# Tiles leave one to a merge, the next pass's first weights lead the queue, h is summed between two products

## The chip, the cores and the metric

The kernel runs on the 8 cores of one Trainium2 chip. Each core works on 4 of the 32 sequences and exchanges nothing with the others, but their transfers share the memory. The metric is the time of one execution on the device in microseconds (us), that of the slowest core; lower is better.

## The reference, cut to what matters

```python
mod = silu(c) @ ada_w + ada_b                       # shift, scale, gate
h = rmsnorm(x, norm_g) * (1 + scale) + shift        # (B, 2048, 1024)
z = h @ w_in + b_in                                 # 8192 columns, eight groups of 1024:
a_v, a_g, b_B, b_C, b_v, b_g, m_a, m_b = split_cols(z)
y_a = (trailing_means(a_v) - a_v) @ pool_w * pool_scale * silu(a_g)
y_b = b_B * dwconv3_causal(b_C * b_v) * silu(b_g)
merged = sigmoid(m_a) * (y_a @ w_out_a) + sigmoid(m_b) * (y_b @ w_out_b)
x = x + gate * (merged @ w_o)
return rmsnorm(x, final_g)
```

## The kernel before, in words

**Passes.** A core has 8192 positions and takes them in 8 passes of 1024. In a pass h lies transposed in SBUF (`hT`, one buffer for even and one for odd passes), and TensorE multiplies it chunk by chunk (128 output columns, 16 matmuls of 128x512) by weights that are fetched for every pass into `wreg`. Passes 0 and 1 work plainly, chunk after chunk. From pass 2 on (`FP = 2`, function `fast_pass`) two chunks form a set, and a set is made of seven half-size products p1 to p7 of 4 matmuls each (`product`, line 755); products p5, p6, p7 and p3 read sums and differences of h in place of h, S[:,0] to S[:,3], which VectorE writes once per pass (`h_sums` for the first three, `h_sum4` for the last). Pass 1 forms the matching sums of weights (`form`) and stores them in DRAM (`rec`), and passes 2 to 7 load whole sets from there (`load_set`, line 2142).

**A merge** is one eighth of the last part of a pass. In passes 0 and 1 merge j is four chunks of 16 matmuls on TensorE, in the order "oa" (y_a times a column block of w_out_a), "m_a" (logits), "ob" (y_b times w_out_b) and "m_b". Their results go round four PSUM buffers Z[0..3] (`Ring`): a chunk may start when the buffer's earlier owner has been read. ScalarE turns both logits into sigmoids (line 1086). VectorE multiplies oa by its sigmoid (line 1451, "the a product", which frees oa's buffer), ob by its own (line 1456, "the b product", which frees ob's) and adds the two into `mg` (line 1460).

**Columns of the next pass.** Between the merges VectorE scales a column block k of the next pass's transposed input (`scale_next`, line 1466, in two buffers `XF`, shown as sb_g) and ScalarE shifts it into `hT` (`shift_next`, line 1069). SyncE loads block k+2 (`load_columns`, sb_g<-xT, 512 KB) as soon as block k has been shifted. VectorE works in program order: a block that has not come holds up the next merge's products behind it.

**Queues.** SyncE issues the DMAs of its queue (q1) in program order and stands still at each wait. In passes 0 and 1 its list holds, merge by merge: the stores of the prepared w_o (`keep_wo`), the columns, the weights for two merges later that are read in kept form (`loads_for`, line 2003), `load_rows` (rows of the pass after next, for the sums of squares, sb_xt and sb_tb), `load_tile` (tiles of x, 512 KB each, to which this pass's output is added in the next pass, sb_xn), the stores of the formed weight sums (`store_sums`, line 2094) and the first sets of pass 2. GpSimd's queue (q0) casts weights from f32 (sb_wreg<-ws, line 1900); a slot of `wreg` may be overwritten when TensorE has used it and, in pass 0, when ScalarE's queue (q10) has stored it in kept form (`keep`, wb<-sb_wreg).

**The start of pass 2.** The first set's products run p1, p6, p2, p5, p7. p1 needs Z[0], which the a product of merge 7 frees; p5 writes into Z[2], which the b product of merge 7 frees; p6 needs ScalarE's copy of p1's half (line 1159, `s1`), p7 its read of p6's result (line 1180, `sq`); the next set's p1 needs that set's weights.

Of the kernel before, what the change touches and what calls it, by code (L numbers as in the profile page):

```python
# [157 lines left out]
def build_nc(nseq):  # L158
# [32 lines left out]
    with ExitStack() as st:  # L191
# [171 lines left out]
        def read_sem(key):  # L363
            return z_read[z_at(key)].sem
# [244 lines left out]
        def tensor(e):  # L609
# [142 lines left out]
            def product(ps, w, block, src, new):  # L752

                for k in range(4):
                    ins = e.matmul(ps, w[:, block, k, :], src[:, k, :], start=(new and k == 0), stop=(k == 3),  # L755
                                   skip_group_check=True)
                return ins
# [39 lines left out]
            def fast_pass(p):  # L797
# [28 lines left out]
                def p5(i):  # L826
                    if i >= 26:
                        e.wait_ge(*c12_out((p, i - 2)))
                    elif i >= 24:
                        e.wait_ge(*c12_out((p, (21, 23)[i - 24])))  # L830
                    elif i >= 3:
                        e.wait_ge(*c12_out((p, i - 3)))
                    elif p == FP:
                        e.wait_ge(*evicted(zr.of((2, 3, 2)[i])[-1]))
                    elif i == 1:
                        e.wait_ge(*o_read((p - 1, "a", 7)))
                    else:
                        e.wait_ge(*c12_out((p - 1, 30 if i == 0 else 31)))
                    product(side_bank(i), wset[slots_of[p, i]], 3, S[:, 0], True)

                def p7(i):
# [13 lines left out]
                for i in range(24):  # L855
                    n, r = divmod(i, 3)
                    p1(i)
                    if i == 0 and p > FP:
                        o_part(p - 1, "b", 7, 0)
                        o_part(p - 1, "b", 7, 1)  # L860
                    if i >= 2:
                        p3(i - 2)
                    if i >= 1:
                        p4(i - 1)
                    if n == 0 and r == 2:
                        tail_half(p - 1, 0, 0)
                    elif n == 1 and r == 0:
                        tail_half(p - 1, 0, 1)
                    elif n >= 1 and r >= 1:
                        tail_half(p - 1, n, r - 1)  # L870
                    p6(i)
                    if i == 0 and p > FP:
                        o_part(p - 1, "b", 7, 2)
                        o_part(p - 1, "b", 7, 3)
                    p2(i)
                    p5(i)
                    p7(i)
                for j in range(8):
                    i = 24 + j
# [408 lines left out]
        def vector(e):  # L1288
# [152 lines left out]
            def merge(p, j):  # L1441
                q = tr.slot["merge", p, j]
                ka, kb = ("o", p, "a", j), ("o", p, "b", j)
                if p == 1:
                    form(("M", j), ("z", 1, 48 + j), ("z", 1, 56 + j))
                e.wait_ge(*(mg_out((p, j - 2)) if j >= 2 else yb_out((p, 7))))
                for side in ("ba" if (p, j) == (0, 0) else "ab"):
                    if side == "a":
                        e.wait_ge(*evicted(("z", p, 48 + j)))
                        e.wait_ge(*ready(ka))  # L1450
                        e.tensor_tensor(out=V[q][:, 0:TP], in0=z_of(ka)[:], in1=T1[q][:],
                                        op=ALU.mult).then_inc(read_sem(ka), 1)
                    else:
                        e.wait_ge(*evicted(("z", p, 56 + j)))
                        e.wait_ge(*ready(kb))
                        e.tensor_tensor(out=T2[q][:], in0=z_of(kb)[:], in1=T2[q][:],
                                        op=ALU.mult).then_inc(read_sem(kb), 1)
                e.wait_ge(*evicted(ka))
                e.wait_ge(*evicted(kb))
                e.tensor_tensor(out=mg[:, j, :], in0=V[q][:, 0:TP], in1=T2[q][:], op=ALU.add).then_inc(mg_out.sem, 1)  # L1460
# [142 lines left out]
            for p in range(FP):  # L1603
                if p == 0:
                    conv(0, 0, ())
                    conv(0, 1, ())
                    fold(3)
                    conv(0, 2, ())
                for n, (side, g) in enumerate(pool_steps(p)):
                    if n == 7:  # L1610
                        square_row(p + 1)
                    chains = [(p, g, 0), (p, g, 1)] if side == "A" else []
                    if side == "A":
                        pool_value(p, g)
                    else:
                        pool_gate(p, g)
                    if fold_after(p, n) is not None:
                        fold(fold_after(p, n))
                    if conv_with(p, n) is not None:
                        conv(p, conv_with(p, n), chains)  # L1620
                    else:
                        for c in chains:
                            chain(*c)
                    if p == 0 and side == "A":
                        form(("A", g), None, None)
                    if p == 0 and n == 3:
                        gate()
                    if p > 0:
                        tail(p - 1, n)
                if p > 0:  # L1630
                    tail(p - 1, 8)
                    tail(p - 1, 9)
                for j in range(8):
                    if p == 1 and j == 7:
                        h_sums(FP)
                    merge(p, j)
                    for k in NEXT_OLD[p].get(j, ()):
                        scale_next(p + 1, k)
                    if p == 0 and j >= 2:
                        for k in {2: (0, 1), 7: (6, 7)}.get(j, (j - 1,)):  # L1640
                            scale_wo(0, k)
                    if new_seq(p) and j >= 4:
                        scale_wo(seq_of(p), 2 * j - 8)
                        scale_wo(seq_of(p), 2 * j - 7)
# [343 lines left out]
        def sync(e):  # L1988
# [239 lines left out]
            for p in range(FP):  # L2228
# [39 lines left out]
                for j in range(8):  # L2268
# [9 lines left out]
                    if j == 4 and p == 0:  # L2278
                        e.wait_ge(*ready(("fold", 0, 1)))
                        e.dma_start(out=fgbc[:], in_=bc_d[1:2, :].to_broadcast([128, 1024])).then_inc(fg_in.sem, 16)  # L2280
                    if j == 1:
                        load_rows(p + 2, 0)
                        if p == 0:
                            load_rows(2, 1)
                    if j == 2:
                        for t in range(4 if p == 0 else 3):
                            load_tile(p, t)
                    loads_for(merge_keys(p, j))
                    if p == 1:
                        store_sums(("M", j))  # L2290
                    if p == 1 and j == 5:
                        load_set(FP, 0)
                    if p == 1 and j == 7:
                        load_set(FP, 1)
            for p in passes:
                fast_pass(p)
            store_tile(LAST, 0)
# [74 lines left out]
```

## Time and profile before

| | |
|---|---|
| median of the 3 runs | 2370.9 us (2359.72, 2370.9 and 2623.84) |
| profiled execution | 2367.25 us; its slowest core's span 2365.7 us, fastest core's 2345.2 us |
| TensorE matmul | 2300.9 us busy, 97% of the span |
| VectorE, ScalarE, GpSimd | 1613.4, 1065.5 and 159.9 us busy |
| DMA | 441.19 MB, mean 186 GB/s |
| chain of waits | TensorE 88%, DMA 6%, VectorE 2% |

On the slowest core, core 7, pass 0's merges take about 221 to 346 us, pass 1 runs to 659 us with its merges from 539 us, and pass 2 starts there. A row of a timeline reads: start, duration, engine, line, operation, output<-inputs, shapes, count, and in brackets how long the engine was idle before it and what released it. TensorE is nearly always busy, so what can be had is read from the few brackets in its rows; the busy shares of the others tell little.

### The profile page before, as it was taken

The numbers are of one execution on the slowest core, as the hardware profiler recorded it, in microseconds if no ns is written. First come the engines' busy times: TensorE is split into PE (matmuls) and PEld (weight loads), VectorE is DVE, ScalarE is ACT, GpSimd is POOL, SyncE is SP. The second block draws the span as 40 slices with busy tenths as digits, with TensorE's granted clock in tenths as the row PEclk, the third lists the DMA queues.
The fourth block names the chain that finished last, engine by engine and source line by source line (L and its number), as shares of the span: only waits on it lengthen the run. The fifth ranks groups of instructions, "written<-read, shape, count | busy, mean of one in ns | idle before, by whom it ended". The sixth has DMA issues, their size and how long they took to land.

```text
span 2365.7 us, 34043 instructions; the slowest of 8 cores (2345.2 to 2365.7 us)
## 1 busy us (share of the span) xinstructions
PE 2300.9 (97%) x10792; PEld 1044.1 (44%) x10792; DVE 1613.4 (68%) x2014; ACT 1065.5 (45%) x1355; POOL 159.9 (7%) x218
## 2 busy tenths in 40 slices
PE   5999989998999999999999999999999999999998
PEld 2444434443444444444444444444444444444443
DVE  4666246774468875788557885688756886578835
ACT  4233133332255543566445654465445554355533
POOL 2111111110000000000000010000000000000000
PEclk9999999999999999999999999999999999999999
DMA  9799988999846665455645666466654656445552
GB/s 275 119 183 204 229 173 157 195 230 217 215 151 203 198 214 191 165 189 192 222 143 171 204 196 230 148 188 198 208 175 144 203 190 226 163 152 170 167 182 81
DMA packets 127916, 441.19 MB, mean 186 GB/s; under 512 B 15224, under 2 KB 15352, under 8 KB 127744
## 3 DMA queue, kind: packets, MB, share of 16 engines
q1 hardware_dynamic: 97792, 382.56, 51.9%
q0 software_dynamic: 19152, 37.23, 11.0%
q10 hardware_dynamic: 10800, 19.23, 2.7%
q8 instruction: 92, 1.51, 0.3%
q14 instruction: 80, 0.66, 0.1%
HBM read 402.76 MB, written 73.44 MB: 201 GB/s over the span
## 4 chain that ended last, share of the span: by engine, by line
PE 88%; DMA 6%; DVE 2%; issue 1%; SPq 1%; ACT 1%; DVEq 0%; ACTq 0%; POOL 0%; POOLq 0%
PE ps_z L755 47%; PE ps_z L614 18%; PE ps_z L777 13%; PE ps_z L793 7%; PE ps_z L662 2%; DMA sb_g<-xT 1%; DMA sb_wreg<-ws 1%; SPq L2227 1%; DMA sb_wreg<-adaw 1%; DMA sb_wreg<-wb 1%; DMA wb<-sb_wreg 1%; DMA rec<-sb_wreg 1%; DMA rs<-sb_stat 1%; DMA sb_wreg<-rec 0%; DVE sb_t L1690 0%
## 5 line engine op out<-in xcount | busy, mean ns | idle before, releaser
L755 PE MATMUL ps_z<-sb_sreg,sb_wreg 128*128 128x512 f16 x3072 | 756.0, 379 | 0.9 <-ACT ps_z L1159 0.9
L755 PE MATMUL ps_z<-sb_hT,sb_wreg 128*128 128x512 f16 x2304 | 591.0, 379 | 4.4 <-DMA sb_wreg<-rec 2.4
L755 PEld LDWEIGHTS ps_z<-sb_sreg,sb_wreg 128*128 128x128 f16 x3072 | 299.9, 98 | 364.6 <-issue 5.7
L614 PE MATMUL ps_z<-sb_hT,sb_wreg 128*128 128x512 f16 x1856 | 407.8, 379 | 2.7 <-DVE sb_wreg L1352 1.1
L755 PEld LDWEIGHTS ps_z<-sb_hT,sb_wreg 128*128 128x128 f16 x2304 | 224.5, 98 | 279.2 <-issue 10.3
L614 PEld LDWEIGHTS ps_z<-sb_hT,sb_wreg 128*128 128x128 f16 x1856 | 181.4, 98 | 221.3 <-issue 3.6
L1202 ACT ACTIVATE sb_t<-ps_z,sb_cvec 128x1024 f32<-128x1024 f32 x144 | 160.3, 1113 | 182.6 <-PE ps_z L755 182.4
L1159 ACT ACTIVATE ps_z<-ps_z 128x512 f32<-128x512 f32 x192 | 111.8, 582 | 159.6 <-PE ps_z L755 159.2
L777 PE MATMUL ps_z<-sb_yb,sb_wreg 128*128 128x512 bf16 x768 | 181.2, 379 | 1.7 <-DVE sb_yb L1701 1.7
L793 PE MATMUL ps_z<-sb_wo,sb_mg 128*128 128x512 bf16 x768 | 181.4, 379 | 0.8 <-DVE sb_xn L1670 0.7
L777 PE MATMUL ps_z<-sb_ya,sb_wreg 128*128 128x512 bf16 x768 | 181.4, 379 | 0.0
L1936 POOL TENSOR_TENSOR sb_nwt<-sb_nwt,sb_mhalf 128x1 f32<-128x1 f32 x62 | 65.3, 1053 | 1691.4 <-DVE sb_nwt L1484 1580.7
L1660 DVE TENSOR_TENSOR sb_t<-ps_z,sb_t 128x1024 f32<-128x1024 f32 x96 | 117.4, 1223 | 27.1 <-PE ps_z L777 27.1
L1690 DVE SCALAR_TENSOR_TENSOR sb_t<-sb_v,sb_cvec,sb_t 128x1024 f32<-128x1024 f32 x96 | 122.9, 1281 | 13.2 <-ACT sb_t L1206 7.8
L1649 DVE TENSOR_TENSOR sb_t<-ps_z,sb_t 128x512 f32<-128x512 f32 x48 | 33.1, 689 | 122.2 <-ACT sb_t L1185 122.2
L777 PEld LDWEIGHTS ps_z<-sb_yb,sb_wreg 128*128 128x128 bf16 x768 | 74.7, 98 | 93.6 <-issue 4.3
L793 PEld LDWEIGHTS ps_z<-sb_wo,sb_mg 128*128 128x128 bf16 x768 | 74.6, 98 | 93.0 <-issue 4.0
L777 PEld LDWEIGHTS ps_z<-sb_ya,sb_wreg 128*128 128x128 bf16 x768 | 75.1, 98 | 90.6
L1466 DVE SCALAR_TENSOR_TENSOR sb_g<-sb_g,sb_Asc,sb_sb 128x1024 f32<-128x1024 f32 x56 | 71.0, 1280 | 62.8 <-DMA sb_g<-xT 61.0
L1900 POOL DMA_DIRECT2D sb_wreg<-ws x116 | 62.2, 540 | 451.6 <-DMA rec<-sb_wreg 134.6
L1069 ACT ACTIVATE sb_hT<-sb_g,sb_mod 128x1024 f16<-128x1024 f32 x56 | 62.9, 1140 | 66.0 <-DVE sb_g L1466 65.8
L1086 ACT ACTIVATE sb_t<-ps_z,sb_cvec 128x1024 f32<-128x1024 f32 x32 | 35.4, 1110 | 114.9 <-PE ps_z L614 114.9
(201 smaller groups left out, 2474.5 us busy)
## 6 DMA issues: line engine op xcount, KB each, us to landing
sb_wreg<-rec SPq DMA_DIRECT2D x192, 896.0 KB, 4.8
sb_xn<-x SPq DMA_DIRECT2D x60, 512.0 KB, 5.6
sb_wreg<-ws POOLq DMA_DIRECT2D x116, 256.0 KB, 10.3
y<-sb_xn SPq DMA_DIRECT2D x57, 512.0 KB, 6.5
sb_g<-xT SPq DMA_DIRECT2D x56, 512.0 KB, 6.1
sb_wreg<-wb SPq DMA_DIRECT2D x112, 256.0 KB, 3.1
sb_xt<-x SPq DMA_DIRECT2D x47, 512.0 KB, 6.3
rec<-sb_wreg ACTq DMA_DIRECT2D x56, 256.0 KB, 8.2
```

What stands on the lines that cost most here:

```text
L614: ins = e.matmul(ps[:, s * 512:(s + 1) * 512], w[:, k, :], src[:, k, s * 512:(s + 1) * 512], start=(k == 0), stop=(k == 7))
L755: ins = e.matmul(ps, w[:, block, k, :], src[:, k, :], start=(new and k == 0), stop=(k == 3), skip_group_check=True)
L777: ins = e.matmul(ps[:, s * 512:(s + 1) * 512], w[:, k, :], src[:, k, s * 512:(s + 1) * 512], start=(k == 0), stop=(k == 7))
L793: ins = e.matmul(Z[3][:, 512:1024], mg[:, k, t * 128:(t + 1) * 128], wo[:, k, h * 512:(h + 1) * 512], start=(k == 0), stop=(k == 7))
L1069: e.activation(out=hT[p % 2][:, k, :], in_=XF[k % 2][:], func=AF.Identity, scale=1.0, bias=mod[:, k, b:b + 1]).then_inc(h_out.sem, 1)
L1159: e.activation(out=pair_of(i)[:, 0:512], in_=pair_of(i)[:, 512:1024], func=AF.Copy).then_inc(s1_out.sem, 1)
L1202: e.activation(out=dst, in_=pair_of(i)[:], func=func, bias=bias, scale=1.0).then_inc(c1_read.sem, 1)
L1466: e.scalar_tensor_tensor(out=XF[k % 2][:], in0=XF[k % 2][:], scalar=Asc[:, k, b:b + 1], in1=rb[:, 0:1024], op0=ALU.mult, op1=ALU.mult).the ...
L1660: e.tensor_tensor(out=t[:], in0=Z[3 if side == "a" else 1][:], in1=t[:], op=ALU.mult).then_inc(o_read.sem, 1)
L1690: e.scalar_tensor_tensor(out=t[:], in0=v[:, i:TP + i], scalar=c_cw(n, i), in1=t[:], op0=ALU.mult, op1=ALU.add).then_inc(taps_out.sem, 1)
L1900: e.dma_start(out=w_as_kept(n), in_=ws_d[place[weight_of(stream[n])]]).then_inc(w_cast[n % NSLOT].sem, 16)
L1936: e.tensor_tensor(out=nwt[:, 17 + 8 * (t % 2):18 + 8 * (t % 2)], in0=s, in1=mhalf[:, 0:1], op=ALU.pow).then_inc(y_rs.sem, 1)
```

## The change

- In the merges of passes 0 and 1 SyncE no longer issues `load_rows(p + 2, 0)` (and in pass 0 `load_rows(2, 1)`) in merge 1 and all tiles in merge 2. A tile goes out in each of merges 3 to 6 (pass 1: 3 to 5), behind that merge's weights; the rows follow in merges 6 and 7.
- `load_set(FP, 1)`, the second set of pass 2, is issued at the head of merge 7 of pass 1 and not at its end, ahead of the store of the last formed sums.
- `h_sums(FP)` runs on VectorE between the a and the b product of pass 1's merge 7, not before that merge.
- On TensorE the first set of pass 2 runs p5 ahead of p6. For the first set of every later pass the order stays; a wait for S[:,0] is added there which the earlier wait for all three sums covers.

```diff
@@ p5, in tensor's fast_pass @@
                     else:
                         e.wait_ge(*c12_out((p - 1, 30 if i == 0 else 31)))
+                    if i == 0:
+                        e.wait_ge(*s_out((p, 1)))
                     product(side_bank(i), wset[slots_of[p, i]], 3, S[:, 0], True)
@@ the loop over sets @@
+                    if i == 0 and p == FP:
+                        p5(i)
                     p6(i)
...
                     p2(i)
-                    p5(i)
+                    if i > 0 or p > FP:
+                        p5(i)
                     p7(i)
@@ merge, in vector, behind the a product @@
+                        if p == 1 and j == 7:
+                            h_sums(FP)
...
                 for j in range(8):
-                    if p == 1 and j == 7:
-                        h_sums(FP)
                     merge(p, j)
@@ the merges in sync @@
-                    if j == 1:
+                    if p == 1 and j == 7:
+                        load_set(FP, 1)
+                    loads_for(merge_keys(p, j))
+                    if 3 <= j < (7 if p == 0 else 6):
+                        load_tile(p, j - 3)
+                    if j == 6:
                         load_rows(p + 2, 0)
-                        if p == 0:
-                            load_rows(2, 1)
-                    if j == 2:
-                        for t in range(4 if p == 0 else 3):
-                            load_tile(p, t)
-                    loads_for(merge_keys(p, j))
+                    if p == 0 and j == 7:
+                        load_rows(2, 1)
                     if p == 1:
                         store_sums(("M", j))
                     if p == 1 and j == 5:
                         load_set(FP, 0)
-                    if p == 1 and j == 7:
-                        load_set(FP, 1)
```

SyncE, merges 0 to 6 of pass 0, before. wob<-sb_wo is `keep_wo`, sb_g<-xT the columns, sb_xn<-x and sb_wreg<-x the tiles.

```order
L2036 DMA sb_xt<-x 128x1024
L2036 DMA sb_tb<-x 128x1024
L2081 DMA wob<-sb_wo 128x1024
L2070 DMA sb_xn<-x 128x1024 x3
L2070 DMA sb_wreg<-x 128x1024
L2081 DMA wob<-sb_wo 128x1024
L2044 DMA sb_g<-xT 128x1024 x2
L2081 DMA wob<-sb_wo 128x1024
L2044 DMA sb_g<-xT 128x1024
L2280 DMA sb_fgbc<-bcv 128x1024
```

The same place now, up to the first weights of pass 1:

```order
L2086 DMA wob<-sb_wo 128x1024 x5
L2049 DMA sb_g<-xT 128x1024 x2
L2075 DMA sb_xn<-x 128x1024
L2086 DMA wob<-sb_wo 128x1024
L2049 DMA sb_g<-xT 128x1024
L2285 DMA sb_fgbc<-bcv 128x1024
L2075 DMA sb_xn<-x 128x1024
L2086 DMA wob<-sb_wo 128x1024
L2049 DMA sb_g<-xT 128x1024 x2
L2075 DMA sb_xn<-x 128x1024
L2086 DMA wob<-sb_wo 128x1024
L2049 DMA sb_g<-xT 128x1024
```

Six transfers of 512 KB that stood ahead of the first columns now stand behind them, one between each pair of column loads.

VectorE, merge 7 of pass 1, before: the sums of h (128x2048), the four of `form`, the a product, the b product, their sum.

```order
L1466 SCALAR_TENSOR_TENSOR sb_g<-sb_g,sb_Asc,sb_sb 128x1024 x2
L1577 TENSOR_TENSOR sb_sreg<-sb_hT 128x2048
L1579 TENSOR_TENSOR sb_sreg<-sb_sreg,sb_hT 128x2048
L1580 TENSOR_TENSOR sb_sreg<-sb_hT 128x2048
L1305 TENSOR_TENSOR sb_u<-sb_wreg 128x512
L1306 TENSOR_TENSOR sb_u<-sb_wreg 128x512
L1309 TENSOR_TENSOR sb_u<-sb_wreg,sb_u 128x512
L1312 TENSOR_TENSOR sb_u<-sb_wreg,sb_u 128x512
L1451 TENSOR_TENSOR sb_v<-ps_z,sb_t_1 128x1024
L1456 TENSOR_TENSOR sb_t_1<-ps_z,sb_t_1 128x1024
L1460 TENSOR_TENSOR sb_mg<-sb_v,sb_t_1 128x1024
```

And now:

```order
L1473 SCALAR_TENSOR_TENSOR sb_g<-sb_g,sb_Asc,sb_sb 128x1024 x2
L1310 TENSOR_TENSOR sb_u<-sb_wreg 128x512
L1311 TENSOR_TENSOR sb_u<-sb_wreg 128x512
L1314 TENSOR_TENSOR sb_u<-sb_wreg,sb_u 128x512
L1317 TENSOR_TENSOR sb_u<-sb_wreg,sb_u 128x512
L1456 TENSOR_TENSOR sb_v<-ps_z,sb_t_1 128x1024
L1584 TENSOR_TENSOR sb_sreg<-sb_hT 128x2048
L1586 TENSOR_TENSOR sb_sreg<-sb_sreg,sb_hT 128x2048
L1587 TENSOR_TENSOR sb_sreg<-sb_hT 128x2048
L1463 TENSOR_TENSOR sb_t_1<-ps_z,sb_t_1 128x1024
L1467 TENSOR_TENSOR sb_mg<-sb_v,sb_t_1 128x1024
```

`form` and the a product stand ahead of the three sums, the b product still behind them.

## Rows read from the trace of the kernel before

**Rows 1.** Cores: span and mean granted clock of four of the eight
```profile
core 0: 2358.9 us, clock 0.996
core 1: 2365.6 us, clock 0.995
...
core 6: 2360.2 us, clock 0.995
core 7: 2365.7 us, clock 0.995
```

**Rows 2.** Core 7, TensorE's waits: total us, times, longest
```profile
PE ps_z L614 <- DVE sb_v L1451: 8.8, 1, 8.8
PE ps_z L614 <- DMA sb_wreg<-wb: 7.1, 1, 7.1
...
PE ps_z L614 <- DMA sb_wreg<-ws: 2.9, 3, 1.7
```

**Rows 3.** Core 7, TensorE's timeline, pass 0, first chunk of merge 5
```profile
302.36 5.33 PE L614 MATMUL ps_z<-sb_ya,sb_wreg 128*128 128x512 bf16 x16 [8.76 <-DVE sb_v L1451]
```

**Rows 4.** Core 7, VectorE's timeline, the column block behind merge 3
```profile
297.18 1.28 DVE L1466 SCALAR_TENSOR_TENSOR sb_g<-sb_g,sb_Asc,sb_sb 128x1024 f32<-128x1024 f32 x1 [13.40 <-DMA sb_g<-xT]
```

**Rows 5.** Core 7, SyncE's issues, pass 0, merges 2 and 3
```profile
248.47 11.43 SPq L2070 DMA_DIRECT2D sb_xn<-x  x3
...
272.58 1.55 SPq L2044 DMA_DIRECT2D sb_g<-xT  x2
```

**Rows 6.** Core 7, DMA issues of 260 to 280 us, last column: median us to landing
```profile
sb_wreg<-ws POOLq DMA_DIRECT2D x4, 256.0 KB, 14.7
sb_g<-xT SPq DMA_DIRECT2D x2, 512.0 KB, 25.1
```

**Rows 7.** Core 7, DMA issues of 300 to 320 us
```profile
sb_g<-xT SPq DMA_DIRECT2D x3, 512.0 KB, 10.3
```

**Rows 8.** Core 7, GpSimd's timeline, the first weights of merge 5
```profile
283.05 1.06 POOL L1900 DMA_DIRECT2D sb_wreg<-ws  x2 [13.65 <-DMA wb<-sb_wreg]
```

**Rows 9.** Core 7, DMA issues of 283 to 284.5 us: those weights
```profile
sb_wreg<-ws POOLq DMA_DIRECT2D x2, 256.0 KB, 10.9
```

**Rows 10.** Core 7, TensorE's timeline, last chunk of pass 1, start of pass 2
```profile
655.73 3.62 PE L614 MATMUL ps_z<-sb_hT,sb_wreg 128*128 128x512 f16 x16
660.57 1.02 PE L755 MATMUL ps_z<-sb_hT,sb_wreg 128*128 128x512 f16 x4 [1.22 <-DVE sb_v L1451]
662.52 1.02 PE L755 MATMUL ps_z<-sb_sreg,sb_wreg 128*128 128x512 f16 x4 [0.93 <-ACT ps_z L1159]
...
668.55 1.89 PE L755 MATMUL ps_z<-sb_hT,sb_wreg 128*128 128x512 f16 x8 [2.41 <-DMA sb_wreg<-rec]
```

**Rows 11.** Core 7, VectorE's timeline, merge 7 of pass 1
```profile
653.96 1.23 DVE L1577 TENSOR_TENSOR sb_sreg<-sb_hT 128x2048 f16<-128x2048 f16 x1 [2.04 <-ACT sb_hT L1069]
...
659.10 1.22 DVE L1451 TENSOR_TENSOR sb_v<-ps_z,sb_t 128x1024 f32<-128x1024 f32 x1
660.78 1.23 DVE L1456 TENSOR_TENSOR sb_t<-ps_z,sb_t 128x1024 f32<-128x1024 f32 x1 [0.47 <-ACT sb_t L1086]
```

**Rows 12.** Core 7, ScalarE's timeline, `sq` of pass 2's first set
```profile
663.81 0.69 ACT L1180 ACTIVATE sb_u<-ps_z,sb_bfold 128x512 f32<-128x512 f32 x1 [1.54 <-DMA rec<-sb_u]
```

**Rows 13.** Core 7, SyncE's issues, the end of pass 1
```profile
638.66 20.92 SPq L2094 DMA_DIRECT2D rec<-sb_u  x2
660.18 16.15 SPq L2142 DMA_DIRECT2D sb_wreg<-rec  x4
```

**Rows 14.** Core 7, SyncE's issues, pass 1, weights of merge 2
```profile
554.88 1.52 SPq L2003 DMA_DIRECT2D sb_wreg<-wb  x2
```

**Rows 15.** TensorE's waits on cores 0, 1 and 6, in this order
```profile
PE ps_z L614 <- DVE sb_v L1451: 0.4, 1, 0.4
...
PE ps_z L614 <- DVE sb_v L1451: 8.5, 1, 8.5
...
PE ps_z L614 <- DVE sb_v L1451: 3.0, 1, 3.0
```

## The prediction

> **What bounds the kernel now.** I read the page first: TensorE is busy for 97% of the span and carries 88% of the chain of waits, so only its idle spots can give time back, and no other engine's load matters. Then the list of cores [rows 1]: the spans differ by up to 20 us, so a gain counts only as far as the core that ends last has it. Then TensorE's waits on core 7, the slowest [rows 2]. Outside the opening three of them are worth naming. One of 8.8 us waits for a product of VectorE in pass 0's merges. One of 7.1 us waits for merge weights of pass 1. Three of 2.9 us together wait for cast weights early in pass 0's merges. A few more stand where pass 2 starts [rows 10]. All of them together are under 25 us.
>
> **Part 1, tiles and rows move behind the columns.** The 8.76 us of [rows 3] are not VectorE's work. VectorE stood for 13.40 us in front of a column block [rows 4]. That block was issued at 272.58 us [rows 5] and came some 25 us later [rows 6]. The reader is to see what stands ahead of it in SyncE's queue: three tiles that were issued from 248.47 us on [rows 5], a fourth, and two loads of rows before them, 3 MB in all. Once that is through, the same kind of load takes 10.3 us [rows 7]. The change takes all 3 MB from ahead of the first columns. From the issue to VectorE's need there were 297.18 - 13.40 - 272.58 = 11.2 us, and of the 13.40 us of waiting 13.40 - 8.76 = 4.6 us did not reach TensorE, since the four PSUM buffers cover that much. So a column may take 11.2 + 4.6 = 15.8 us without a cost, and 10.3 fits. The stall goes: 8.76 us. The 16 matmuls behind it took 5.33 us against 3.62 for 16 at full speed [rows 3, 10], another 1.71. Sum on core 7: 10.5 us. Cores 1, 6 and 0 have the same wait with 8.5, 3.0 and 0.4 us [rows 15].
>
> What is late next: the weights of merge 5. They were issued at 283.05 us [rows 8], behind a store of ScalarE's queue, and took 10.9 us [rows 9], so they were there at 293.95, hidden by the stall. Without it TensorE asks for them at 302.36 - 8.76 = 293.6. That costs 0.35 us by this trace; if they take the 14.7 us of [rows 6], as next to a full queue of SyncE, it is 4.2 us. I take 0.35, because the store ahead of them also gets a lighter queue, and keep 4.2 for the range.
>
> The 2.9 us of waits for cast weights [rows 2] fall in 249 to 259 us. The tiles go out at 248.47 at the earliest [rows 5], behind older work of the same queue, and that queue needed until some 25 us after 272.58 to get through [rows 6]. So in 249 to 259 us it was moving its older transfers, which the change leaves. I book nothing; the bounds are 2.9 us gained and, from [rows 6], some 4 us lost if a later merge's weights run beside a tile. The Trainium skill, DMA: Bandwidth & Descriptors, section Queues, rings and completion order, lets an engine consume one queue's descriptors in their order and take turns between queues. By that rule the waits of 2.9 us stay whole, where the rows alone would also allow the gain.
>
> The moved transfers have time. The tiles are first used in pass 1, over 40 us after merge 6 begins. The first rows of pass 2 go out near 335 us and are wanted by ScalarE at about 347; even one that takes 15 us is covered, because TensorE can run four chunks of 3.45 us ahead. In pass 1 the rows go out near 639 us for a use at 670. Cost nothing; were the cover gone, it would be the few us by which a load exceeds its 12.
>
> **Part 2, pass 1's merges.** The 7.1 us for merge 2's weights stay. They were issued at 554.88 us [rows 14], held back by a small round trip through DRAM and queued behind three output tiles of 512 KB. The change moves only what was issued later than that. Bounds: 0, and 7.1 gained if the load of rows right behind it competed after all.
>
> **Part 3, the start of pass 2.** The second set now leaves at the head of merge 7. Before, SyncE was held from 638.66 for 20.9 us by the store of the last sums, and the set went out at 660.18 [rows 13] and kept TensorE for 2.41 us [rows 10]. Its conditions are met when merge 6 has left TensorE, near 645.5 us. Even 15 us to land is early for a use at 666, so the wait goes.
>
> The a product moves from 659.10 [rows 11] to about 654.3 us: `form` fits into the 2.04 us in which VectorE waited for ScalarE. So p1 starts right behind the last chunk, at 660.57 - 1.22 = 659.35. But p5, now second, writes the buffer that the b product frees. The b product waits for the last sigmoid, which waits for TensorE's last chunk, so it stays at 660.78 [rows 11]. It ends at 662.0, and with the 0.25 us between a product's end and TensorE's start (659.10 + 1.22 against 660.57) p5 starts at 662.26. That is no earlier than p6 started before, 662.52. Then come p5, p6, p2, each 0.86 to 0.9 us. p7 waits for `sq`, 0.69 us [rows 12] behind p6's end at 664.0, and starts at 665.1. Its end is 666.0, where before it was 668.55 - 2.41 = 666.14. So moving the sums and p5 gives 0.1 us, on every core; with p6 left first, p7 would end about 0.9 us sooner by the same steps. The next set's p4 then waits some 0.3 us for ScalarE, where the 2.41 had hidden it. Part 3 is worth 2.41 + 0.1 - 0.3 = 2.2 us on cores that waited for the set and nothing on the others. In passes 3 to 7 the added wait is met by the time p6 has run: nothing.
>
> **The sum.** Core 7: 2365.7 - 10.5 + 0.35 - 2.2 = 2353.4. Core 1, without part 3: 2365.6 - 8.5 + 0.35 = 2357.5 or less. Core 6: 2360.2 - 3.0 = 2357.2. Core 0: 2358.9 - 0.4 = 2358.5, and it becomes the last. The other four ended at 2357.9 us or earlier and lose nothing. The span falls from 2365.7 to 2358.5, by 7.2 us, though core 7 gains 12.3. Against the profiled execution's own 2367.25 us that is 2360.0. The median of the runs is 3.7 us above the profiled one and the lowest 7.5 us below it, so runs of the new kernel may well lie between 2352 and 2364.
>
> **Rivals.**
> *A, the stall changes its place.* With the 8.76 us gone, the cast weights are the next to be late, and the tiles now run beside the loads of merges 5 to 7. For it: 14.7 us against 10.9 [rows 6, 9], and only 0.35 us of play. Against it: core 0 hardly stalled and got these weights. At 4.2 us for merge 5 and again for merge 7, core 0 ends at 2358.5 + 8.4 = 2366.9, the time is 2363 to 2369, no gain. The Trainium skill, same page and section, has the turns between queues go packet by packet. By that rule a queue of SyncE that never runs dry slows GpSimd's weights in all of merges 3 to 6, which is this rival's time; [rows 6] with its 14.7 us agrees, and [rows 9] less so.
> *B, slower.* In merges 4, 5 and 6 each column now stands behind a tile, in merge 4 and 5 also behind the 512 KB of final_g or a second column. It decides at 15.8 us from issue to landing; above that each us is one of TensorE's, three times. At 20 us it is 4.2 x 3 = 12.6 us, and core 0 ends at 2371, the time is near 2373. For it: 25.1 us behind 3 MB. Against it: at most 1 MB stands ahead now, and 10.3 us were measured with about that much [rows 7].
> *C, more.* Pass 1's 7.1 us go too, because less traffic of all cores meets there: core 0 ends near 2351 and the time is 2348 to 2354.
> *D, nothing at all*, since p5's early place and its wait eat what the sums give: this holds for part 3's 0.1 us but cannot touch part 1.
>
> **How the numbers follow.** Forecast, a gain of 4 to 12 us: 0.60. A with D, within 4 us of before: 0.22. B, slower by 4 to 15: 0.07. C, a gain over 12: 0.11. The time is 2360. Its range adds the scatter of the runs: 2348 below, which leaves out part of C, and 2370 above, which leaves out B and part of A. None of these cases reaches 2%, or 47 us, which is about what a measurement of this kernel can tell from no change. So within 2% has 0.98, and 0.01 is left on either side for what no row shows.
>
> **What would show it.** In the new profile: no wait of TensorE for the a product in pass 0, and columns that land in 8 to 13 us; a wait of under 1 us for merge 5's weights (A: over 3). The 7 us in pass 1's merge 2 still there on cores 0, 6 and 7. Pass 2's p1 without idle time, about 2 us idle in front of p5 and released by the b product, none in front of the next set's p1. Core 0 or 6 last. It is wrong if core 7 keeps a column wait, or if the slowest core has a weight wait in merges 5 to 7 that it did not have.

## The result and the profile after

| | before | changed |
|---|---|---|
| median of 13 runs each | 2369.8 us | 2360.2 us (2348.4 to 2800.2) |
| ratio to before [95%] | | 0.9932 [0.9906, 0.9958] |
| profiled execution, slowest span | 2367.25, 2365.7 us | 2348.57, 2347.0 us |
| TensorE matmul | 2300.9 us, 97% | 2299.1 us, 98% |

The kernel is 0.7% faster, 16 us by the ratio. The median of all 13 runs also holds executions in which a die ran at a lower clock, and the ratios in this document leave such executions out. The nine others that the record lists for the changed kernel have a median of 2349.9 us: six took 2348.4 to 2354.1 us, the profiled one among them, and three took 2359.7 to 2360.4. In each of those three the two cores of one pair end last (2358.1 and 2351.2, 2358.6 and 2355.5, 2357.5 and 2358.8 us), with a granted clock of 0.995 to 0.997. That looks like a stall that came back on one pair; they left no trace, so it is not shown, and "none" and "0" for the changed kernel below are those of one execution. The forecast of 2360.0 meets the reported median and misses the profiled execution by 11.4 us.

The list of cores, changed kernel (span, mean granted clock), against [rows 1]:

```profile
core 0: 2339.7 us, clock 0.999
core 1: 2345.4 us, clock 0.999
core 2: 2341.1 us, clock 0.997
core 3: 2347.0 us, clock 0.998
core 4: 2341.1 us, clock 0.998
core 5: 2345.8 us, clock 0.999
core 6: 2340.7 us, clock 0.999
core 7: 2345.2 us, clock 0.999
```

All eight now lie within 7.3 us, where before it was 20.5. Core 0, which the prediction had gaining 0.4 us, gained 19.2; where from is told below.

Core 7, TensorE's waits (total us, times, longest), against [rows 2]:

```profile
PE ps_z L614 <- DMA sb_wreg<-ws: 4.9, 5, 1.7
...
PE ps_z L755 <- DVE sb_t L1463: 2.0, 1, 2.0
```

The rows for the a product and for wb weights are gone, here and on every other core. The ws waits of this core stayed (1.7 of the 4.9 lie in the opening). New is one wait of 2.0 for the b product.

Core 7, TensorE's timeline: the first chunk of merge 5 of pass 0 (against [rows 3]), then the start of pass 2 (against [rows 10]):

```profile
295.87 3.62 PE L614 MATMUL ps_z<-sb_ya,sb_wreg 128*128 128x512 bf16 x16
...
637.75 3.62 PE L614 MATMUL ps_z<-sb_hT,sb_wreg 128*128 128x512 f16 x16
641.20 1.03 PE L755 MATMUL ps_z<-sb_hT,sb_wreg 128*128 128x512 f16 x4
644.28 1.89 PE L755 MATMUL ps_z<-sb_sreg,sb_wreg 128*128 128x512 f16 x8 [2.05 <-DVE sb_t L1463]
...
647.95 2.12 PE L755 MATMUL ps_z<-sb_hT,sb_wreg 128*128 128x512 f16 x8
```

The chunk has no bracket and 3.62 us in place of 5.33. Pass 2's p1 follows the last chunk without a gap, p5 and p6 (x8) start 3.08 us later, and no bracket names `rec`.

Core 7, VectorE's timeline, against [rows 4] and [rows 11]:

```profile
299.94 2.48 DVE L1473 SCALAR_TENSOR_TENSOR sb_g<-sb_g,sb_Asc,sb_sb 128x1024 f32<-128x1024 f32 x2
...
639.96 1.22 DVE L1587 TENSOR_TENSOR sb_sreg<-sb_hT 128x2048 f16<-128x2048 f16 x1
642.80 1.22 DVE L1463 TENSOR_TENSOR sb_t<-ps_z,sb_t 128x1024 f32<-128x1024 f32 x1 [1.63 <-ACT sb_t L1091]
```

No wait for a column, and the sums end 1.6 us before the b product has its sigmoid, so they hold nobody up.

Core 7, DMA issues of 302.5 to 317 us and of 283.2 to 284.5 us (median us to landing), against [rows 6] and [rows 9]:

```profile
sb_g<-xT SPq DMA_DIRECT2D x3, 512.0 KB, 9.6
...
sb_wreg<-ws POOLq DMA_DIRECT2D x2, 256.0 KB, 6.3
```

Columns land in 9.6 us; over 285 to 320 us the medians of the eight cores are 7.4 to 10.3, where 25.1 had been one. Merge 5's weights, issued at 283.3, were there at about 290 and wanted at 295.87.

**Where the unforeseen part came from.** Merge 2 of pass 1 needs its weights 8 chunks of 3.45, or 27.6 us, after merge 0 begins. SyncE issues them behind the store of the row factors (`rs`), their load back (`sb_sb<-rs`) and three output tiles. Before, core 7: SyncE's queue, the landing of those weights, and TensorE's first chunks of merges 0 and 2:

```profile
522.67 16.97 SPq L2003 DMA_DIRECT2D sb_wreg<-wb  x3
...
540.67 1.19 SPq L2048 DMA_DIRECT2D rs<-sb_stat  x1
552.64 0.32 SPq L2051 DMA_DIRECT2D sb_sb<-rs  x1
```

```profile
sb_wreg<-wb SPq DMA_DIRECT2D x1, 256.0 KB, 18.7
```

```profile
538.89 3.62 PE L614 MATMUL ps_z<-sb_ya,sb_wreg 128*128 128x512 bf16 x16
...
573.78 6.14 PE L614 MATMUL ps_z<-sb_ya,sb_wreg 128*128 128x512 bf16 x16 [7.10 <-DMA sb_wreg<-wb]
```

The weights went out at 554.88 [rows 14], 16.0 us into merge 0, and took 18.7: 34.7 against 27.6 is the wait of 7.1. The chunk behind it took 6.14 us for 3.62, so that stall cost 9.6 us and not 7.1. The same in the changed kernel, core 7, where merge 0 begins at 530.69:

```profile
531.47 1.00 SPq L2053 DMA_DIRECT2D rs<-sb_stat  x1
539.53 0.32 SPq L2056 DMA_DIRECT2D sb_sb<-rs  x1
...
542.22 1.95 SPq L2008 DMA_DIRECT2D sb_wreg<-wb  x2
```

```profile
sb_wreg<-wb SPq DMA_DIRECT2D x1, 256.0 KB, 13.0
```

Issue 11.5 us into merge 0 and 13.0 to land make 24.5, with 3.1 to spare. Three things got shorter: `rs` leaves 0.8 us after merge 0's start instead of 1.8, the round trip takes 8.1 us instead of 12.0, the landing 13.0 instead of 18.7. None of these instructions was moved. Core 7's round trip is the shortest of the eight. Over all eight cores the means are: issue 15.3 us into merge 0 before and 12.6 now, landing 15.4 and 12.5. Their sum goes from 30.7 to 25.1 us, and the need of 27.6 lies between. What shortened them is the question of the experiments.

Core 7's sum with it: 8.76 + 1.71 (column stall and its slow matmuls) + 7.10 + 2.52 (wb stall and its own) + 2.41 + 0.1 - 0.3 = 22.3 us, less 2.3 us by which this core came later to merge 5 than before (295.87 against 302.36 - 8.76 = 293.60), is 20.0; its span fell by 20.5.

Core 0 gained 19.2 us though it hardly had a column stall. Two of its rows before, TensorE in pass 0's merge 1 and in pass 1's merge 2:

```profile
247.95 6.45 PE L614 MATMUL ps_z<-sb_yb,sb_wreg 128*128 128x512 bf16 x16 [3.27 <-DMA sb_wreg<-ws]
...
569.46 6.12 PE L614 MATMUL ps_z<-sb_ya,sb_wreg 128*128 128x512 bf16 x16 [6.10 <-DMA sb_wreg<-wb]
```

Neither is there now. The second is 6.10 + 2.50 = 8.6 us. The first, with two shorter waits for cast weights behind it, is 4.5 us of waiting and 2.8 of slow matmuls, 7.3 in all. Another 2.6 us were ahead of merge 1 already, where the change moves nothing. Summed over the cores the cast-weight waits of 240 to 275 us are 17.8 us before, 13.9 now, and 7.1 to 22.9 in the experiments below, on other cores each time; core 0 has 0 to 8.0 us of them in the kernels with pass 0's new order. So about half of core 0's gain is scatter between two executions.

### The profile page after: what moved, and what is told of

Its sections match the earlier page's. It is cut to its first block, busy times and chain, and to the rows that moved or that the text cites. A ratio compares the mean times of both kernels' runs of the same rounds, so it can differ in the third digit from the quotient of the medians.

```text
span 2347.0 us, 34049 instructions; the slowest of 8 cores (2339.7 to 2347.0 us)
## 1 busy us (share of the span) xinstructions
PE 2299.1 (98%) x10792; PEld 1044.4 (44%) x10792; DVE 1613.9 (69%) x2014; ACT 1065.6 (45%) x1355; POOL 158.6 (7%) x218
## 4 chain that ended last, share of the span: by engine, by line
PE 93%; DMA 2%; DVE 2%; SPq 1%; issue 1%; ACT 1%; DVEq 0%; ACTq 0%; POOLq 0%
PE ps_z L755 48%; PE ps_z L614 22%; PE ps_z L777 14%; PE ps_z L793 7%; PE ps_z L662 2%; DMA sb_xn<-adaw 1%; SPq L2232 1%; DMA sb_wreg<-ws 1%; DMA rec<-sb_wreg 1%; PE ps_z L696 0%; PE ps_z L646 0%; SPq L2228 0%; DVE sb_yb L1706 0%; DVE sb_t L1695 0%; DVE sb_xn L1675 0%
## 5 line engine op out<-in xcount | busy, mean ns | idle before, releaser
L1665 DVE TENSOR_TENSOR sb_t<-ps_z,sb_t 128x1024 f32<-128x1024 f32 x96 | 117.4, 1223 | 27.6 <-PE ps_z L777 27.6
```

Source lines behind the costliest of these rows:

```text
L1665: e.tensor_tensor(out=t[:], in0=Z[3 if side == "a" else 1][:], in1=t[:], op=ALU.mult).then_inc(o_read.sem, 1)
```

## The experiments

The kernels were timed in groups, each with the kernel before beside it, and each ratio is to that. W is the sum, over the 8 cores of one profiled execution, of TensorE's waits for wb weights in pass 1. Before it is 39.5 us, some 31.1 in merge 2 and 8.5 in merge 4 (cores 1, 3 and 4), whose weights stood behind the three tiles of merge 2. After it is 0.

| kernel | ratio to before [95%] | waits for the a product, pass 0 | W, us |
|---|---|---|---|
| changed | 0.9932 [0.9906, 0.9958] | none | 0 |
| pass 0 only | 0.9937 [0.9915, 0.9959] | none | 24.0 |
| pass 1 only | 0.9996 [0.9981, 1.0011] | all cores, 1.1 to 14.0 | 44.5 |
| start of pass 2 only | 1.0022 [0.9987, 1.0057] | 4 cores, 4.5 to 12.5 | 52.6 |
| p6 first | 0.9927 [0.9902, 0.9952] | none | 6.1 |
| rows of pass 1 back | 0.9939 [0.9921, 0.9957] | none | 0.7 |
| tiles of pass 1 back | 0.9934 [0.9917, 0.9952] | none | 5.4 |
| 8.6 us of matmuls more, all cores | 0.9976 [0.9959, 0.9994] | none | 16.4 |
| weights lead, p6 first | 0.9923 [0.9896, 0.9949] | none | 0 |
| the same again | 0.9909 [0.9884, 0.9934] | none | 0 |
| before, odd cores late | none (2371.1 and 2371.5 us) | all cores | 20.5 |
| before, all cores late | 1.0039 [1.0018, 1.0060] | all cores | 46.5 |
| changed, even cores late | none (2361.1 and 2362.4 us) | none | 2.7 |

**Pass 0 alone.** Rows and tiles of pass 0 in their new places, all else as before:

```diff
-                    if j == 1:
+                    if j == 1 and p in (1,):
                         load_rows(p + 2, 0)
...
-                    if j == 2:
+                    if j == 2 and p in (1,):
...
+                    if 3 <= j < (7 if p == 0 else 6) and p not in (1,):
+                        load_tile(p, j - 3)
+                    if p not in (1,):
+                        if j == 6:
+                            load_rows(p + 2, 0)
...
```

> The kernel before with the new places of tiles and rows in pass 0's merges alone. Theory (the columns' queue): the wait for the a product in merge 5 of pass 0 is gone on all cores (before: 0.4 to 8.8 us), columns land in 8 to 13 us; the span of cores falls by 3 to 10 us. On pass 1's wait for w_out weights (before 0 to 7.1 us, after 0 on all cores) the theories differ. Own queue (rows and tiles of pass 1 hurt it): the wait is still there, 4 to 7 us on most cores. Aftermath (pass 0's stalls put the cores out of step or leave the DMA engines behind): it is gone or under 2 us here.

No core waits for the a product any more and the ratio is that of the whole change. But core 0 still waits for wb twice:

```profile
558.77 3.61 PE L614 MATMUL ps_z<-sb_ya,sb_wreg 128*128 128x512 bf16 x16 [3.17 <-DMA sb_wreg<-wb]
...
593.51 5.97 PE L614 MATMUL ps_z<-sb_ya,sb_wreg 128*128 128x512 bf16 x16 [6.95 <-DMA sb_wreg<-wb]
```

The first is merge 2's wait, the second merge 4's. Over the cores merge 2's fell from 31.1 to 6.8 us, while merge 4's, with the three tiles still ahead of its weights, are 17.2 against 8.5. So pass 0's part carries the gain in time; of W it took merge 2's larger part and nothing of merge 4's.

**Pass 1 alone.** The same edit with the passes exchanged.

> The kernel before with the new places of tiles and rows in pass 1's merges alone. Own queue: pass 1's weight wait (merge 2) is gone on all cores, pass 0's a product wait of up to 9 us stays. Aftermath: the weight wait of merge 2 stays at 2 to 7 us on most cores; only the second one, of merge 4 (3 us on cores 1 and 4 before), is gone, since the tiles no longer stand ahead of its weights.

No gain. Merge 2's waits are 36.5 us, another 8.1 fell into merge 0, and merge 4's are gone, as the reading called aftermath expected. So the new order of pass 1's queue by itself does not remove merge 2's waits, but it does remove merge 4's: in none of the eight profiles with pass 1's tiles in their new place does a core wait there, and in five of the six with the old place three to six cores do, 8.5 to 17.2 us in sum.

**Start of pass 2 alone.** The changed kernel with all tiles and rows of both passes back in merges 1 and 2.

> The new kernel with tiles and rows back in merges 1 and 2 of both passes: it has only the early second set, the sums of h between the two products and p5 ahead of p6. By the prediction: 2.05 us idle ahead of p5, none ahead of p1 and none (before: up to 2.4) ahead of the second set; p7's end 0.1 us sooner. Gain 0.1 us on cores that did not wait for the set, 2.2 on the others; ratio 0.999. Rival: the early set competes with the stores behind it and gives nothing, the 2.4 us come back in front of the third set.

The 2.05 us ahead of p5 stand on all cores and no core waits for `rec`: part 3 as predicted, and too small to be measured (1.0022, 0.9987 to 1.0057). W is not smaller. Cores 4 to 7 had a granted clock of 0.976 to 0.988 in this profile; on cores 0 to 3 alone W is 32.3 against 15.3 before.

**p6 first.** The changed kernel with the old order of the first set:

```diff
-                    if i == 0 and p == FP:
-                        p5(i)
                     p6(i)
...
-                    if i > 0 or p > FP:
-                        p5(i)
+                    p5(i)
```

> The new kernel with pass 2's first set in its old order p1, p6, p2, p5, p7. Prediction: p5's early place costs, since p6 is ready before the b product has freed p5's buffer. Idle ahead of p6 about 1.2 us in place of 2.05 ahead of p5, p7 ends 0.6 to 0.9 us sooner. Rival: p6 waits as long, since its copy on ScalarE stands behind the last sigmoid: no difference in where p7 ends.

TensorE at the start of pass 2, core 7:

```profile
642.93 1.03 PE L755 MATMUL ps_z<-sb_hT,sb_wreg 128*128 128x512 f16 x4
645.10 1.02 PE L755 MATMUL ps_z<-sb_sreg,sb_wreg 128*128 128x512 f16 x4 [1.14 <-ACT ps_z L1161]
...
648.55 2.12 PE L755 MATMUL ps_z<-sb_hT,sb_wreg 128*128 128x512 f16 x8
```

1.14 us idle on all eight cores instead of 2.05. In the changed kernel p7 waits 0.2 us as well, behind its late p6. So from p1's start to the next set's first row (2.12 us, x8) it is 5.62 us here and 6.75 in the changed kernel: p5's early place costs 1.1 us, where the prediction had worked out 0.9. In whole times it is below what the intervals resolve.

**Rows of pass 1 back, tiles of pass 1 back.** In the changed kernel, `load_rows` of pass 1 again in merge 1, or its three tiles again in merge 2.

> The new kernel with the one load of rows of pass 1 back in merge 1 (512 KB, behind merge 2's weights in the queue). If it competed with those weights, although it is issued after them, the wait for merge 2's weights is back on half the cores or more with 2 to 5 us. If the queue serves them in order, as the prediction took it, nothing changes: 0 to 2 us on a few cores, core spans with a median of 2345 us as in the new kernel.

> The new kernel with pass 1's three tiles back in merge 2, ahead of merge 4's weights. Both theories: no wait in merge 2, but one of 1 to 7 us for merge 4's weights on three to six cores, as with pass 0's part alone; median of the core spans 3 us above the new kernel's. Rival: with no other delay before it the weights of merge 4 still come in time, no difference.

W stays at 0.7 and 5.4, all of it in merge 2, on one core each. With the tiles back, both theories had expected waits in merge 4; none came, the rival's result: merge 4's weights come in time when nothing else delays them. Loads issued right behind merge 2's weights hardly slow them. That is what the prediction read from [rows 14], and it agrees with the Trainium skill, DMA: Bandwidth & Descriptors, section Queues, rings and completion order, by which an engine takes one queue's descriptors in order. It also leaves the vanished 31.1 us of merge 2 to pass 0 or to chance.

**The stall's length without the stall.** 40 matmuls more (8.6 us) ahead of merge 5's first chunk in pass 0 of the changed kernel, on all cores:

```diff
+                if key == ("o", 0, "a", 5):
+                    for _ in range(40):
+                        e.matmul(z_of(key)[:, 0:512], wsl[n % NSLOT][:, 0, :],
+                                 src[:, 0, 0:512], start=True, stop=True)
```

> The new kernel with 40 more matmuls in pass 0 (the buffer of merge 5's first chunk is written 40 times over before the chunk is computed), so TensorE loses 8.6 us at the place of the old stall, on every core alike. If the old stall delayed pass 1's weights through this core's own queues, the wait in pass 1's merge 2 comes back on most cores (2 to 7 us), core spans rise by 8.6 plus that. If it did so by putting the cores out of step, or not at all, no wait comes back: the core spans rise by 8.6 us, median 2354, and no more.

Against 0.9932 the ratio is 10 us up, about the 8.6 us of the matmuls. Six cores wait for no wb weights. Cores 2 and 3 wait 10.0 and 6.4 us, and they are the one pair that enters pass 1's merges in step (0.8 us apart; the other pairs 9.2, 13.4 and 4.8):

```profile
581.22 5.89 PE L614 MATMUL ps_z<-sb_ya,sb_wreg 128*128 128x512 bf16 x16 [10.02 <-DMA sb_wreg<-wb]
```

So neither expectation holds whole: the wait came back, but on one pair and not on most cores.

**What the profiles say together.** I then took, in all kernels with the original load order of pass 1's merge 0 (12 profiles, 48 pairs of cores 0-1, 2-3, 4-5, 6-7), the distance between the two starts of pass 1's merge 0, each counted from its own core's first instruction (how far those lie apart no record here tells), and the waits for wb in the 30 us behind it:

| | pairs | waits of a pair | weights issued, after merge 0's start | landing |
|---|---|---|---|---|
| under 4.5 us apart | 14 | 8.9 us | 18.9 us | 13.8 us |
| 4.5 us or more | 34 | 1.5 us | 13.1 us | 13.0 us |

A core's wait goes with the sum of the last two (correlation 0.87), as 27.6 us would have it. Between pairs in step and apart the larger part is the issue, 5.8 us later. Most of that stands ahead of the round trip: `rs` leaves 3.6 us behind merge 0's start for pairs in step and 0.4 us ahead of it for pairs apart, and the round trip takes 12.7 against 10.9 us. What holds `rs` back was not followed.

The table has a rival in it. Thirteen of the 14 pairs in step belong to the five kernels that keep pass 0's column stall. Among those kernels alone, pairs in step wait 8.4 us and the 7 pairs apart 4.1, with landings of 14.0 and 13.9. In the seven kernels without the stall the 27 pairs apart wait 0.8 us and land in 12.7, and the one pair in step waits 16.4. So in these profiles the landing goes with the stall and not with the distance. The waits still go with the distance inside each set, but the table makes the link look simpler than it is. Over nine profiles (before and the first eight rows of the table above), distance and wait correlate with -0.65 for these pairs; for cores paired otherwise, 0-2, 0-3 or 0-4, with +0.2 to +0.4. In the kernel before three of four pairs were under 4.5 apart (2.5, 3.8, 3.1), in the changed one none (5.7, 6.0, 6.0, 4.5).

**Moving the distance by hand.** A loop of extra matmuls ahead of pass 0's last merge whose count depends on the core:

```diff
+                if key == ("o", 0, "a", 7):
+                    with e.Fori(0, nc.partition_id([e.engine]) % 2 * 10 + 1):
+                        for _ in range(4):
+                            e.matmul(z_of(key)[:, 0:512], wsl[n % NSLOT][:, 0, :],
+                                     src[:, 0, 0:512], start=True, stop=True)
```

In its control the count is 11 on all cores; in the changed kernel the even cores were delayed, by 28 matmuls.

> The kernel before, with extra matmuls of 512 columns ahead of the last merge's a product of pass 0: 4 on cores 0, 2, 4, 6 and 44 on cores 1, 3, 5, 7, so the odd core of each pair enters pass 1 some 8.6 us later than it did (40 x 0.216). In the profile of before the pairs stand 2.5, 9.2, -3.8 and 3.1 us apart there (odd minus even) and the waits for pass 1's wb weights sum to 10.0, 0, 7.0 and 14.1 us. Theory of the step (two cores that share one path to memory issue their 3 MB of weight reads at once): the pairs now stand about 11, 18, 5 and 12 us apart and each pair waits at most 3 us for wb, 8 in all against 31 before, while a product's wait for the cast column (0 to 9 a core) is untouched since it lies ahead. Odd cores then end about 8.6 + 0.9 minus their lost waits later than before, even cores some 3 us earlier (2354 to 2358). Rival (the old column stall itself, through the issue of the wb loads 1.9 us later against merge 0, makes the waits): they remain, 25 to 35 us over the 8 cores, on both cores of two or three pairs.

> The control of the kernel with late odd cores: the kernel before with the same loop on all 8 cores, 44 extra matmuls each, so all enter pass 1 8.6 to 9.5 us later and the offsets inside a pair stay as in the kernel before (0 to 9 us, about half of the pairs under 4.5). Theory of the step: pairs under 4.5 us apart wait 7 to 14 us for wb in sum, 20 to 35 us over the 8 cores; spans 9.5 us over before, median of cores near 2369. Rival (later in itself is what lets the loads land): at most 8 us over the 8 cores, as in the kernel with the odd cores late.

> The changed kernel with extra matmuls ahead of the last merge's a product of pass 0: 32 on cores 0, 2, 4, 6 and 4 on the odd ones, so that even cores enter pass 1 some 6.0 us later. In the changed kernel the odd core is 5.7, 6.0, 6.0 and 4.5 us behind the even one there, and nobody waits for wb. Theory of the step: pairs come to within 3 us of each other (where the order in a pair is the usual one) and such a pair waits 7 to 14 us for wb in sum, over the 8 cores 15 to 45 us, though no column is stalled in pass 0. Rival (the changed kernel has room by its own queue order, whatever its pair does): 0 to 5 us over the 8 cores, as in the kernels with only rows or tiles of pass 1 put back.

The loop did what it should. Odd cores late, TensorE of core 0 and then of core 1, the loop and the start of pass 1's merge 0:

```profile
334.33 1.03 PE L638 MATMUL ps_z<-sb_ya,sb_wreg 128*128 128x512 bf16 x4
...
542.39 3.62 PE L614 MATMUL ps_z<-sb_ya,sb_wreg 128*128 128x512 bf16 x16
```

```profile
328.08 9.76 PE L638 MATMUL ps_z<-sb_ya,sb_wreg 128*128 128x512 bf16 x44 [0.31 <-issue]
...
544.88 3.62 PE L614 MATMUL ps_z<-sb_ya,sb_wreg 128*128 128x512 bf16 x16
...
578.32 4.00 PE L614 MATMUL ps_z<-sb_ya,sb_wreg 128*128 128x512 bf16 x9 [5.66 <-DMA sb_wreg<-wb]
```

Core 1 came to the loop 6.3 us early, so the delay brought this pair together, and it waited. By pair, with odd cores late: 2.5, 10.4, 5.2 and 12.2 us apart with waits of 9.2, 0, 0.9 and 0. With all late: 3.3, 4.1, 1.6 and 2.9 apart with waits of 4.2, 12.1, 11.7 and 1.4. One core of that control, core 5:

```profile
583.12 5.08 PE L614 MATMUL ps_z<-sb_ya,sb_wreg 128*128 128x512 bf16 x16 [6.86 <-DMA sb_wreg<-wb]
...
616.95 3.51 PE L614 MATMUL ps_z<-sb_ya,sb_wreg 128*128 128x512 bf16 x8 [4.57 <-DMA sb_wreg<-wb]
```

Both kernels have a like stall in pass 0 (3.0 to 10.0 and 2.2 to 12.5 us), the same loop and the same order of loads. In these early waits they differ as 10.1 to 29.4 us, in the direction of the theory of the step; the "3 us a pair at most" failed on the pair that the delay brought together. Over all of pass 1 it is 20.5 to 46.5, with merge 4's waits, which hit pairs that stood apart as well (5.5 us on core 5). The control itself has early waits like before, 29.4 against 31.1 us, so coming later does not by itself let the loads land. The third kernel told nothing: in three pairs the even core was already behind, and the delay drove them 16.3, 7.2 and 7.4 us apart. None of its pairs came into step, and W is 2.7.

**A version with more room.** p6 first, and in pass 1's merge 0 the weights of merge 2 leave between the store of `rs` (`spread_front`) and its load back (`spread_back`); the output tiles follow:

```diff
-                    spread_rows(2)
-                    store_tile(0, 5)
+                    spread_front(2)
...
                     loads_for(merge_keys(p, j))
+                    if j == 0 and p > 0:
+                        spread_back(2)
+                        for t in (5, 6, 7):
+                            store_tile(0, t)
```

> A version to beat the new kernel: pass 2's first set in its old order, and in pass 1's merge 0 the weights of merge 2 are issued between the two halves of the round trip through DRAM, ahead of it and of the three output tiles. Expected: weights issued some 10 us earlier, no wait for them on any core in any run; idle in front of p6 1.14 us. Median of the core spans 2343.5, slowest core 2349 against 2352 of the new kernel. Rival: the output tiles, now later, hold up the columns or the tiles behind them, and the wait comes back in merge 3 or 4.

> The same kernel as the one with p6 first and the wb loads ahead of pass 0's row factors, timed again in more rounds since only two undisturbed times stood behind it: ratio to before 0.992 (0.990 to 0.995), 1.14 us idle ahead of the two big products at pass 2's start on all cores, no wait over 2 us for wb weights on pairs that stand over 4.5 us apart. If the lead of the loads is worth nothing beside p6 first, it is the 0.9927 of that kernel again.

SyncE, core 7, second time:

```profile
530.74 0.84 SPq L2057 DMA_DIRECT2D rs<-sb_stat  x1
534.34 7.23 SPq L2005 DMA_DIRECT2D sb_wreg<-wb  x2
544.02 0.32 SPq L2062 DMA_DIRECT2D sb_sb<-rs  x1
```

The first weights go out 3.8 us into merge 0 (530.59) and not 11.5, and in two profiles nobody waits for wb. One of these eight pairs was in step (4.1 us), too few to show that the lead is what protects it. The five executions behind its two ratios took 2348.9 to 2353.1 us, the nine of the changed kernel 2348.4 to 2360.4. Its ratios are the lowest of the study, but the intervals overlap with the changed kernel's.

## Why the prediction was right and where it was wrong

*Part 1, the column stall: right.* It had to vanish on all cores and did, also where it had been 0 to 5 us; columns land in 7.4 to 10.3 us against the 15.8 that the prediction allowed; the slow matmuls went with it. Pass 0's edit alone has the gain.

*Merge 5's weights: safe side.* Booked with 0.35, measured 0 on all cores. They landed in 6.3 us, faster than the 10.9 of [rows 9], so rival A's 4.2 did not come, nor its turns between two queues at a visible price: GpSimd's weights issued in 285 to 320 us, beside the tiles, took 8.1 to 11.4 us by core. The ws waits early in pass 0 stayed in sum (13.9 us over the cores against 17.8) and on core 7 (3.2 against 2.9), as booked. By core they scatter, which the sum for core 0 left out: 4.5 us before and none now. Rival B's columns of 20 us did not appear.

*Part 2, "the 7.1 us for merge 2's weights stay": wrong.* This is the step that failed: the wait was booked as unchanged and measured 0 on all cores. The order of the queue was read rightly, and both kernels with a part of pass 1 put back confirm it. The error was to take the three terms of that wait (when `rs` leaves, the round trip, the landing) as fixed because none of their instructions moved. All three shortened on core 7. The part also passed over merge 4's waits (8.5 us on cores 1, 3 and 4), which moving pass 1's tiles does remove. Of rival C's two halves the result came true, the loss of both stalls at 2348 to 2354 us, and its reason in part: it spoke of traffic of all cores that meets, and what the profiles single out is the partner of a pair. The stall also cost its slow matmuls, 2.5 us, which the prediction counted for the first stall and not for this one.

*Hence "core 0 last at 2358.5": wrong.* Core 0 ended at 2339.7, by 8.6 us for the stall of part 2 and by about 10 for scatter ahead of it; the last was core 3 with 2347.0. That the forecast of 2360.0 stands next to the reported median of 2360.2 is luck: the median falls on one of the three executions near 2360, whose reason no trace shows, and the sum that gave 2360.0 holds a core 0 that keeps its wait, which the profiled execution does not have. By the ratio the gain is 16 us, outside the 4 to 12 of the case given 0.60 and inside rival C's.

*Part 3: right to 0.2 us.* p1 without a gap, p5 3.08 us behind p1 (2.91 by the sum), released by the b product, no `rec` wait. The next set's row of 8 takes 2.12 us for 1.89, so 0.2 us idle where the sum had 0.3. From the last chunk's start to that row core 7 takes 10.20 us for 12.82, less the 0.2 a gain of 2.4 against the 2.2 forecast. The 0.9 us for p5's place came out as 1.1 in the run with p6 first.

*What stays open.* That partners in step wait more is an association over 48 pairs, and most of those in step also had pass 0's stall. So whether the stall's end or the new distance took merge 2's waits away is not settled. The one direct trial moved it the right way, but with the stray differences of four pairs each. What the partners contend for was not measured. Nor is it shown why the changed kernel keeps them apart; the profile before suggests that a stall of unequal length, 8.8 us on one core and 3.0 on its partner, takes away the lead that one of them had.

## What to carry to other kernels

Before calling a wait for a transfer untouched, write it as issue, round trips and landing against the time of need, and bound each of them by its spread over the cores: [rows 14]'s 34.7 against 27.6 us was a margin problem that a few us anywhere upstream could close. Count the slow matmuls behind each stall, not only behind the first. And a stall that differs from core to core may also change how cores meet later: here the fix was worth more than its own rows, and why is only in part known. Last, the core that one profile shows as the next slowest may be so by scatter: core 0's place here rested on about 10 us that the next execution did not have.

## What the runs showed of the hardware

After the shortest waits TensorE's next 16 matmuls ran at full speed (3.61 us after waits of 1.0 us with pass 1's order alone on core 1 and 1.7 us before on core 7), after long ones not: 5.33 after 8.8, 5.97 after 6.95, 6.14 after 7.1, 5.89 after 10.0. Waits of 2 to 3.3 us went either way: 3.61 after 3.17 (pass 0 only, core 0), but 5.3 after 2.0 (before, core 6) and after 3.3 (changed, core 3). The granted clock of core 7 before was 0.58 of full in 573 to 580 us, behind the wait of 7.1, and 1.00 in 580 to 590: part of the stretch at the lower of the two levels, 1.2 GHz, the rest at 2.4. The Trainium skill, TensorE: Matmul & The Clock Gate, Part 1, has the same two levels.

A 512 KB column took 25 us behind 3 MB of its own queue and 7.4 to 10.3 with one tile between two columns; the first of merge 2's 256 KB weight loads in pass 1 took 10.3 to 18.7 us before, in one and the same place of the program, by core.
